# Two PSUM banks in place of three for scores, sums of squares and transposes, and four in place of three for projections

## The edit

The ring has a size, `nring`. From the first windowed group to the seventh causal head it is two banks, and bank 2 goes to the projections, which then have four; the last causal head has a ring of three again. The value matmul of a step is emitted after the scores of the two steps that follow it, in all heads, the last included.

```diff
     def rbank(self):
-        b = self.ring % 3
+        b = self.ring % self.nring
         self.ring += 1
         return b
...
         self.nbank = 0
-        self.banks = [3, 4, 5]
+        self.banks = [3, 4, 5, 2]
+        self.ring, self.nring = 0, 2
...
             self.diff_head(h)
+        self.ring, self.nring = 0, 3
         self.fil += self.gram()
         self.diff_head(7)
...
                     q.append((n, par, kb, front(n, par, kb)))
-                    if len(q) > 3:
+                    if len(q) > 2:
                         back(*q.pop(0))
...
                     q.append((c, m, j, front(c, m, j)))
-                    if len(q) > 3:
+                    if len(q) > 2:
                         back(*q.pop(0))
```

More of the change, by code:

```diff
@@ L56, in __init__ @@
         self.ring = 0
+        self.nring = 3
         self.fil = []
```

## What the kernel has to compute

```python
u = rms_norm(h, g_attn)
qa, ka, va, qd, kd, vd = jnp.split(u @ w_in, SPLITS, axis=-1)
# group A: 16 query heads of 64, 2 key/value heads, window 128, sinks
qa, ka = rms_norm(qa, qn_swa), rms_norm(ka, kn_swa)
ya = swa_sink_attention(qa, ka, va, sinks, slopes_swa)
# group B: 8 heads, each two 64-wide causal maps and one 128-wide value
qd, kd = rms_norm(qd, qn_diff), rms_norm(kd, kn_diff)
od = diff_attention(qd, kd, vd, lam, slopes_diff)     # softmax1 - lam*softmax2
yd = rms_norm(od, g_sub) * (1 - lam_init)
h = h + concat(ya, yd) @ w_out
u2 = rms_norm(h, g_ffn)
h = h + (silu(u2 @ w_gate) * (u2 @ w_up)) @ w_down
h = h + sigmoid(rms_norm(h, g_ple) @ w_ple_gate) * rms_norm(p @ w_ple_proj, g_ple_out)
```

## Baseline

| | before |
|---|---|
| time, median of 3 runs | 3171.88 us (3164.76 to 3466.34) |
| the profiled execution: time | 3166.56 us |
| the profiled execution: span of its slowest core | 3165.0 us |
| PE busy | 3031.2 us (96%) |
| DVE busy | 1545.3 us (49%) |
| ACT busy | 1070.1 us (34%) |
| POOL busy | 674.7 us (21%) |
| PE busy in 200 to 330 us, 330 to 430 us | 118.36 us, 89.34 us |
| PE busy in 430 to 930 us | 92.10 to 96.61 us of each 100 |
| PE busy in 930 to 1030 us | 89.60 us |
| PE busy in 1030 to 1330 us | 99.50 to 99.53 us of each 100 |

### Its profile

How to read it: one execution, slowest core, us unless ns; L and a number is a source line. 1 busy time by engine, 2 the same in 40 slices (tenths; PEclk the granted TensorE clock), 3 DMA queues, 4 the chain that set the end, 5 groups by cost and what they waited for, 6 DMA issues and landing times.

```text
span 3165.0 us, 48784 instructions; the slowest of 8 cores (3159.1 to 3165.0 us)
## 1 busy us (share of the span) xinstructions
PE 3031.2 (96%) x16784; PEld 1521.7 (48%) x17100; DVE 1545.3 (49%) x2432; ACT 1070.1 (34%) x1906; POOL 674.7 (21%) x603
## 2 busy tenths in 40 slices
PE   5889899999989999999999999999999999999998
PEld 2446566666555444444444444444444444444444
DVE  6767655555553115765666222255666650001555
ACT  4576666666674222122222111122222221112111
POOL 4412200000001331122222111122222221111333
PEclk8999999999999999999999999999999999999999
DMA  8221211010233678544544789854544448986853
GB/s 216 83 59 36 50 23 35 20 35 9 59 93 128 196 186 197 117 89 85 92 82 90 150 169 198 164 95 82 93 82 92 83 85 181 193 174 176 214 164 109
DMA packets 90783, 354.62 MB, mean 112 GB/s; under 512 B 9424, under 2 KB 17872, under 8 KB 74544
## 3 DMA queue, kind: packets, MB, share of 16 engines
q0 software_dynamic: 28768, 177.68, 33.0%
q1 hardware_dynamic: 61776, 173.81, 17.2%
HBM read 459.92 MB, written 68.68 MB: 167 GB/s over the span
## 4 chain that ended last, share of the span: by engine, by line
PE 86%; DVE 5%; issue 3%; ACT 2%; DMA 2%; POOL 0%; DVEq 0%; ACTq 0%; SPq 0%; POOLq 0%
PE psall L789 31%; PE psall L841 18%; PE psall L737 7%; PE psall L857 7%; PE psall L602 6%; PE psall L687 3%; PE psall L622 3%; PE psall L668 3%; PE psall L769 3%; DMA arena<-xT 1%; DVE arena L1112 1%; PE psall L868 1%; DVE arena L1159 1%; DMA arena<-w_down 1%; PE psall L611 1%
## 5 line engine op out<-in xcount | busy, mean ns | idle before, releaser
L789 PE MATMUL psall<-arena 128*128 128x512 bf16 x4500 | 986.6, 379 | 5.4 <-ACT arena L1002 0.6
L789 PEld LDWEIGHTS psall<-arena 128*128 128x128 bf16 x4592 | 449.3, 98 | 542.6 <-issue 1.2
L841 PE MATMUL psall<-arena 128*128 128x512 bf16 x2760 | 607.8, 380 | 8.1 <-DMA arena<-w_down 5.1
L602 PE MATMUL psall<-arena 128*128 128x512 bf16 x1520 | 455.9, 382 | 10.9 <-DVE arena L1112 8.6
L841 PEld LDWEIGHTS psall<-arena 128*128 128x128 bf16 x2816 | 276.1, 98 | 339.6 <-issue 9.2
L1002 ACT ACTIVATE arena<-psall 128x512 f32<-128x512 f32 x246 | 146.8, 597 | 663.8 <-PE psall L789 660.1
L957 ACT ACTIVATE arena<-psall 128x512 bf16<-128x512 f32 (+3 forms) x640 | 320.4, 533 | 138.3 <-PE psall L668 60.8
L1353 DVE TENSOR_TENSOR arena<-psall,arena 128x512 f32<-128x512 f32 x64 | 41.2, 686 | 510.8 <-PE psall L841 494.5
L687 PE MATMUL psall<-arena 128*128 128x129 bf16 x2176 | 226.5, 220 | 2.9 <-DVE arena L1184 1.8
L857 PE MATMUL psall<-arena 128*128 128x512 bf16 x1004 | 224.9, 379 | 1.1
L1051 ACT ACTIVATE arena<-arena,cstt 128x1024 bf16<-128x1024 f32 x32 | 36.7, 1148 | 558.6 <-DVE arena L1353 558.6
(11 more groups left out here) (164 smaller groups left out, 3280.0 us busy)
## 6 DMA issues: line engine op xcount, KB each, us to landing
arena<-hbuf SPq DMA_DIRECT2D x96, 512.0 KB, 9.6
arena<-w_gate POOLq DMA_DIRECT2D x44, 1024.0 KB, 8.0
arena<-w_up POOLq DMA_DIRECT2D x44, 1024.0 KB, 8.0
arena<-w_down POOLq DMA_DIRECT2D x64, 704.0 KB, 8.8
hbuf<-arena SPq DMA_DIRECT2D x64, 512.0 KB, 7.4
arena<-w_in POOLq DMA_DIRECT2D x17, 1024.0 KB, 8.2
arena<-xT SPq DMA_DIRECT2D x16, 1024.0 KB, 9.8
arena<-xT SPq DMA_DIRECT2D x32, 512.0 KB, 5.9
```

What stands on the lines that cost most here:

```text
L602: mm = pe.matmul(ps[b], lhsT=wB[wi % 3][:, k, c0:c0 + 128], rhs=uT[:, k, tc * 512:tc * 512 + 512], start=k == 0, stop=k == 15)
L789: mm = pe.matmul(ps[bank], lhsT=weights[:, k0 + k, c0:c0 + 128], rhs=u[:, k, :], start=first and k == 0, stop=done and k == 7, skip_group_ ...
L841: mm = pe.matmul(ps[bb[t]], lhsT=wd[q % 3][:, f % 22, :], rhs=aT[:, f, t * 512:t * 512 + 512], start=f == 0, stop=f == NF - 1)
```

## On the chip

The edit cost 2.1% of the run time.

| | before | after |
|---|---|---|
| time, median | 3174.42 us (5 runs) | 3236.76 us (5 runs) |
| the profiled execution: span of its slowest core | 3165.0 us | 3235.2 us |

The changed kernel takes 1.0212 times the time of the kernel before, 95% interval 1.0195 to 1.0229: about 67 us more. A part of the runs on either side was disturbed by a lower clock on one die, and the ratios leave those out.

What follows compares the result with a forecast made beforehand. TensorE, one ordered stream over 90% busy, was taken to bound the heads. Waits of 23 us at sums of squares, 13 us at transposes and a few us in the last head made about 38 us on 3168: 3206 us, range 3172 to 3265.

Steps and rivals of the forecast that it cites:

- The fourth projection bank gives nothing: Projection matmuls of the heads: they idle 0.9 us in all over 1132 records, so a fourth bank can gain only that.
- A price of 0.2 us for each of 64 transposes, 13 us: Transposes taking places in the ring: 0.2 us of new TensorE wait on each of 64, 13 us, sizes estimated.
- A price of 0.3 us for each of 76 sums of squares, 23 us: Sums of squares taking places in the ring: 0.3 us of new wait on each of 76, 23 us, sizes estimated.
- ScalarE's bursts use up the slack of two steps: Scores waiting for exponentials: two steps leave about 0.8 us of slack, used up where ScalarE has a sum of squares.
- The shorter distance: Value matmuls in the last head: there only the shorter distance acts, and it costs a few us.
- The windowed groups: Strongest way past 2% slower: bursts on VectorE, already the releaser there, stop most steps; over 2% slower had chance 0.25.

## Review

### Why the prediction was wrong in its size

The direction and the kind of cost (scores that wait for a bank of the ring) were right, and the size was little more than half: 38 us were predicted and about 67 us measured (1.0212, interval 1.0195 to 1.0229). The main cause is that transposes share a ring of only two banks with the scores. With the transposes alone moved to a bank of their own the two stages of the heads got 36.5 us shorter, of the 65.7 us by which the change had lengthened them.

- *The fourth projection bank gives nothing*: right in the total. The prediction read it from 0.9 us of idle time before the query and key projections; the value projections, which use the same banks, idled another 1.3 us that it did not count. Without the fourth bank and the rest as changed, the kernel took 1.0201 times the time of before, against 1.0212 with it.
- *A price of 0.2 us for each of 64 transposes, 13 us*: this is the term that was mis-sized. Moving them away gave back 36.5 us: 20.5 us in the windowed groups and 16.0 us in the causal heads. That is 0.57 us each (36.5 / 64), or 0.62 us for each of the 59 that fall into the ring of two. The prediction had read how long a causal score's exponential takes to free a bank (1.13 us against 0.98 us between two scores), but not how long VectorE's addition takes to free that of a windowed score. After a transpose the next score needs the bank of the score just before it, and 21 of the 28 waits for the addition came there, with 21.6 of 25.0 us. VectorE nearly always had the normalisation of a value sum to do before that addition (27 of the 28 waits), and at 7 of them the end of a projection chunk, which can wait for ScalarE, as at the longest, 2.41 us. In the causal heads the copy that empties a transpose's bank stood behind the end of such a chunk in five of six waits.
- *A price of 0.3 us for each of 76 sums of squares, 23 us*: too high. Giving them their own bank, with the transposes still in the ring, changed the stages by +1.4 and -4.2 us, though a lower clock may hide a few us in the first. The ring of two with the transposes out of it still costs 16.7 us over a ring of three at the same shorter distance of value matmuls, 14.2 us of it in the causal heads; that is the sums' places and the two-step distance of scores together, and the runs don't split it further. That this term was too high made up for a part of the transposes' price; so far the sum came near by luck.
- *ScalarE's bursts use up the slack of two steps*: borne out in the causal heads. With the exponential of the scale factors cut to 8 of 512 columns, so that the instruction took 0.21 us instead of 0.63 us in 56 chunks, they got 16.4 us shorter, and scores' waits for exponentials fell from 14.1 to 6.6 us. Whether this gain and that of the transposes would add up was not run, and how much of it the ring of three would have had as well neither.
- *The shorter distance (a value matmul comes after two further scores, not three) acts only in the last head, a few us*: wrong. Alone, with three banks in the ring, it makes 1.0033 (1.0020 to 1.0046) times the time of before: 5.2 us in the windowed groups and 6.4 us in the causal heads. The sum had no term for it before the last head.
- *The windowed groups*: they stood in the prediction as a risk and had no term of their own in the sum. They gave 28.2 of the 65.7 us, 43%, with 25.0 us of waits for VectorE's addition in place of 5.2 us. That risk was named with the right releaser, but not most steps were stopped: 28 waits for it among 124 scores.

In steps on one core: 11.6 us from the distance, 16.7 us from the ring of two without transposes in it, 36.5 us from the transposes in it, 0.9 us with the fourth projection bank, together 65.7 us. The price of a step depends on what was there before it, since the waits overlap.

### What to carry to other kernels

Before a ring of buffers is made smaller, list everything that takes a place in it and what frees each place, and follow that reader in its own engine's order: with two places, one foreign entry leaves a single buffer, and the slack is then a queue of another engine and not a number of steps. Read the idle time of the side that is to get the buffer first: here 2.2 us before all projections (0.9 and 1.3 us) were all that it could give back. A buffer that is lent for a stage has to come back too: one score waited 4.3 us for it. When stops are priced from a profile, count the matmul's busy time too, since about half of the loss in the causal heads (18.0 of 37.5 us) stood there.

### What the runs showed of the hardware

The granted clock fell for a few us after a stop in the middle of dense work. The changed kernel in 10 us stretches (columns as in the table by stage):

```profile
360.00:370.00 10.00, 7.87 (x58) 3.89 (x59) 7.47 (x18) 5.92 (x11) 1.16 (x1) 1.00 0.16 52
370.00:380.00 10.00, 6.87 (x40) 2.97 (x40) 5.57 (x12) 5.65 (x11) 1.16 (x1) 0.83 0.00 1
```

After the idle 2.41 us that end at 375.40, score matmuls took 0.58 and 0.63 us instead of 0.38 us, and from 378.90 on 0.38 us again. Between these two times the granted clock was 0.51, the lower of its two levels (1.2 GHz), and before and after it was 1.00 (2.4 GHz). It fell in the same way after the 4.3 us for which a score of the last head waited for bank 2, and in the kernel before after 2.95 us of idle time at the start of its last head. In the heads of the kernel before one stretch of 10 us was below full clock (0.83), in the changed kernel two (0.83 and 0.66). By these shares the clock adds at most 3.4 us to the loss, an estimate (5.1 us less 1.7 us); it does blur the run with the sums of squares alone on their own bank, which had eight such stretches.
